# Moving the last block's two merge additions from GpSimd to VectorE, and a weight split behind two low parts

**Trace summary.** One profiled execution on the slowest core, in us unless ns is written; L12 is line 12 of the kernel. 1 busy time (PEld: TensorE's weight loads), 2 busy tenths in 40 slices (PEclk: granted clock), 3 DMA queues, 4 the chain that ended last, 5 costly groups with the idle time before them and its releaser, 6 DMA issues.

```text
span 386.6 us, 6651 instructions; the slowest of 8 cores (384.6 to 386.6 us)
## 1 busy us (share of the span) xinstructions
PE 371.0 (96%) x2691; PEld 348.4 (90%) x2691; DVE 256.5 (66%) x365; ACT 208.4 (54%) x353; POOL 25.9 (7%) x38
## 2 busy tenths in 40 slices
PE   7989999999999999998999999999999999999990
PEld 6989999999899999998999988998889988999870
DVE  2778999878777656999756754477436765377534
ACT  3785944866468544435445943564436643465420
POOL 0041100002000003561000000000000000000000
PEclk9999999999999999999999999999999999999996
DMA  7999565355354545356756577355864577455303
GB/s 206 307 296 298 189 204 167 110 163 158 115 164 151 157 143 192 124 170 180 243 172 210 158 229 204 126 196 182 241 195 127 199 213 213 129 193 184 108 1 109
DMA packets 18926, 68.88 MB, mean 178 GB/s; under 512 B 2192, under 2 KB 2320, under 8 KB 18896
## 3 DMA queue, kind: packets, MB, share of 16 engines
q1 hardware_dynamic: 18576, 67.77, 56.1%
q0 software_dynamic: 320, 0.69, 0.6%
HBM read 66.72 MB, written 1.05 MB: 175 GB/s over the span
## 4 chain that ended last, share of the span: by engine, by line
issue 55%; PE 35%; DVE 3%; DMA 2%; POOL 2%; ACT 0%; POOLq 0%; DVEq 0%; SPq 0%
PE PS L224 9%; PE PS L225 8%; PE PS L226 8%; DMA XW<-xw 2%; PE PS L267 1%; POOL z_raw L1186 1%; PE PS L261 1%; PE PS L263 1%; PE PS L262 1%; DVE z_raw L1064 1%; POOL z_raw L1184 1%; PE PS L292 1%; DVE M_lo L1070 1%; PE PS L293 1%; PE PS L294 1%
## 5 line engine op out<-in xcount | busy, mean ns | idle before, releaser
L765 DVE TENSOR_TENSOR W_lo<-RAW,W_hi 128x1024 fp32r<-128x1024 f32 x116 | 145.0, 1253 | 33.5 <-ACT W_hi L530 33.1
L530 ACT ACTIVATE W_hi<-RAW 128x1024 fp32r<-128x1024 f32 x116 | 122.2, 1054 | 82.6 <-PE PS L513 42.9
L224 PE MATMUL PS<-H_hi,W_hi 128*128 128x256 f32 (+1 forms) x496 | 142.8, 288 | 0.0
L225 PE MATMUL PS<-H_lo,W_hi 128*128 128x256 f32 (+1 forms) x496 | 141.3, 285 | 0.0
L226 PE MATMUL PS<-H_hi,W_lo 128*128 128x256 f32 (+1 forms) x496 | 141.2, 285 | 0.0
L224 PEld LDWEIGHTS PS<-H_hi,W_hi 128*128 128x128 f32 x496 | 95.6, 193 | 2.9 <-issue 2.3
L225 PEld LDWEIGHTS PS<-H_lo,W_hi 128*128 128x128 f32 x496 | 95.7, 193 | 0.1
L226 PEld LDWEIGHTS PS<-H_hi,W_lo 128*128 128x128 f32 x496 | 95.7, 193 | 0.0
L1099 DVE TENSOR_TENSOR XW<-XW 128x256 f32<-128x256 f32 x32 | 13.6, 425 | 35.9 <-ACT XW L732 35.9
L732 ACT ACTIVATE XW<-PS 128x256 f32<-128x256 f32 x32 | 12.3, 383 | 35.8 <-PE PS L226 35.5
L511 PE MATMUL PS<-W_hi,M_hi 128*128 128x512 f32 x64 | 24.9, 389 | 0.0
(11 more groups left out here) (173 smaller groups left out, 545.1 us busy)
## 6 DMA issues: line engine op xcount, KB each, us to landing
RAW<-weights SPq DMA_DIRECT2D x116, 512.0 KB, 4.1
XW<-xw SPq DMA_DIRECT2D x3, 832.0 KB, 11.6
mem_x<-memT SPq DMA_DIRECT2D x2, 512.0 KB, 13.6
yT<-G SPq DMA_DIRECT2D x4, 256.0 KB, 3.5
XW<-xw SPq DMA_DIRECT2D x1, 864.0 KB, 6.3
C<-small SPq DMA_DIRECT2D x1, 640.0 KB, 9.6
XW<-XW POOLq DMA_DIRECT2D x4, 128.0 KB, 7.8
mem_x<-gfin SPq DMA_DIRECT2D x1, 512.0 KB, 5.9
```

The lines of the kernel that those rows point to most:

```text
L224: pe.matmul(out, wh, hi, start=start, stop=False, skip_group_check=shared)
L225: pe.matmul(out, wh, lo, start=False, stop=False, skip_group_check=shared)
L530: act.activation(W_hi[s % W_SLOTS][:], RAW[s % RAW_SLOTS][:], ACT.Copy).then_inc(sig["w_hi"], 1)
L765: dve.tensor_tensor(lo[:], raw, f32(hi[:]), ALU.subtract).then_inc(sig["w_lo"], 1)
```

**Timings so far.**

- median of 3 runs: 388.67 us (388.19 to 388.72)
- profiled execution, its own time: 388.47 us
- its span, slowest core (core 0): 386.6 us (all cores 384.6 to 386.6)
- TensorE matmuls busy: 371.0 us, 96%
- VectorE, ScalarE, GpSimd busy: 256.5 us (66%), 208.4 us (54%), 25.9 us (7%)
- TensorE's waits from 165 us to the end: 1.2 us once for M_lo of L1070, 0.3 us once for W_lo of L765
- GpSimd busy between 176 and 180 us: 0.00 us

**Task.**

```
gates  = sigmoid(h @ w_gate + b_gate)                 # three gates per channel
merged = gates[0] * (o_a @ wb_a) + gates[1] * (o_b @ wb_b) + gates[2] * (o_m @ wb_m)
x = x + merged @ w_out
hf = rms_norm(x)
x = x + square(relu(hf @ w_ff1)) @ w_ff2              # then a last rms_norm
```

**Patch.** The last block's (m = 7) two additions are done by VectorE, right behind its `terms`, with a semaphore of their own. The low parts of blocks 6 and 7 both stand in front of the last `split_lo` of the stage (the W_lo of the third w_out strip), where only the one of block 6 stood before. GpSimd's loop and ScalarE's wait are fitted to that.

```diff
 # ScalarE
             for m in range(BRANCH):
                 split_hi(BRANCH0 + m + W_SLOTS)
-                act.wait_ge(sig["merged_sum"], 2 * m + 2)
+                if m < BRANCH - 1:
+                    act.wait_ge(sig["merged_sum"], 2 * m + 2)
+                else:
+                    act.wait_ge(sig["last_sum"], 2)
                 act.activation(M_hi[:, m * T:(m + 1) * T], term[m % 2][:, 0:T], ACT.Copy, scale=0.5)\
                     .then_inc(sig["merged_hi"], 1)
 # VectorE
+            def last_sums(m):
+                t3 = term[m % 2]
+                dve.wait_ge(sig["term_ready"], m + 1)
+                dve.tensor_tensor(t3[:, 0:T], t3[:, 0:T], t3[:, T:2 * T], ALU.add).then_inc(sig["last_sum"], 1)
+                dve.wait_ge(sig["last_sum"], 1)
+                dve.tensor_tensor(t3[:, 0:T], t3[:, 0:T], t3[:, 2 * T:3 * T], ALU.add).then_inc(sig["last_sum"], 1)
+
             terms(0)
             split_lo(BRANCH0 + LO_AHEAD)
-            for m in range(1, BRANCH):
+            for m in range(1, BRANCH - 1):
                 terms(m)
                 merged_low(m - 1)
                 split_lo(BRANCH0 + m + LO_AHEAD)
+            terms(BRANCH - 1)
+            last_sums(BRANCH - 1)
+            merged_low(BRANCH - 2)
             merged_low(BRANCH - 1)
+            split_lo(BRANCH0 + BRANCH - 1 + LO_AHEAD)
 # GpSimd
-            for m in range(BRANCH):
+            for m in range(BRANCH - 1):
                 t3 = term[m % 2]
                 pool.wait_ge(sig["term_ready"], m + 1)
```

More of the change, by code:

```diff
@@ L161, in build @@
             scored masked row_max neg_max shifted exp_done den_done rden_done p_ready turned probsT_copied pv_done o_hi o_ready
-            gate_ready term_ready merged_sum merged_hi merged_ready
+            gate_ready term_ready merged_sum last_sum merged_hi merged_ready
             x1_ready hf_hi hf_ready x1_turned x1_copied x1_sum x1_ms r2_ready
```

**Forecast.** The prediction took TensorE to bound the kernel where the change acts. Its sum was 1.2 us less, perhaps 0.1 lost at the tie, taking 388.67 to 387.5 us, with a range of 387.1 to 388.3.

**Outcome.** About level: a run takes 0.29% less time than it did.

The changed kernel takes 387.31 us (median of 11 runs) against 388.54 us for the kernel before, timed beside it (median of 11). The ratio is 0.9971, with a 95% interval of 0.9958 to 0.9984, which on 388.54 us is 1.13 us less (0.6 to 1.6). Timed again later in the same way it gave 0.9974 (0.9961 to 0.9986).

A forecast was written before the change was run, and what follows sets the result against it.

The forecast's parts named there:

- The low part is late because of the split in front of it and because of GpSimd's sums: Last merged block: M_lo is late because GpSimd does two sums and VectorE puts a 1.76 us split before the subtraction.
- TensorE's wait for that low part falls from 1.22 us to 0 to 0.2: Eighth k of the first w_out strip: TensorE's wait for M_lo of block 7 goes from 1.22 us to 0 or 0.2.
- Two additions of 0.42 us with 0.04 between: VectorE behind the products of block 7: two additions of 0.42 us, handover of 0.04 each, end at about 174.6.
- The split shrinks from 1.76 to 1.23 us as GpSimd is idle: Moved split on VectorE: starts at about 175.5, takes 1.23 us instead of 1.76 beside idle GpSimd; W_lo at about 176.7.
- A tie at the third strip between its W_lo and TensorE, perhaps 0.1 us lost: Third w_out strip: W_lo is there at about 176.7, TensorE needs it at 176.8; perhaps 0.1 us lost.
- What is taken off reaches the end: After the handover to the w_out strips: no later TensorE wait is listed, so what is taken off should reach the end.
- The way to the other side, additions of 0.8 us and a split of 1.76: VectorE additions take 0.8 us each, split stays 1.76; W_lo at about 178.2, third strip 0.2 us later, time 388.9 us.

**Why the prediction was right.**

It foresaw 387.5 us, in a range of 387.1 to 388.3, from one wait taken away; the kernel took 387.31 us. The main cause of the gain is that TensorE hardly stands still any more for the low part of the last merged block. Before, 1.37 us were lost to it between two matmuls of the first w_out strip pair (the list of waits has 1.22); in the changed kernel it is 0.14 us. Of these 1.23 us 0.93 are still there when the third strip starts, and 0.90 at the last matmul of the kernel, on every one of the eight cores; the measured gain of 1.13 us (0.6 to 1.6) holds that. That 1.13 lies nearer to the 1.1 to 1.2 us that were foreseen than to the 0.90 of the traces is chance within that interval: one step of the sum was off, as told below.

- *The low part is late because of the split in front of it and because of GpSimd's sums.* Right, and both are needed. With the new order alone, on a core at full clock, the wait was 0.70 us and the third strip came 0.21 us sooner than before; with the sums alone on VectorE it came 0.39 us sooner; with both 0.93 us.
- *TensorE's wait for that low part falls from 1.22 us to 0 to 0.2.* Right: 0.14 us by the gap between the matmuls, 0.18 us as the wait of the weight load.
- *Two additions of 0.42 us with 0.04 between.* They took 0.42 and 0.43 with 0.04 between. M_lo of block 7 was foreseen 2.9 us behind the start of the products and was there after 2.83.
- *The split shrinks from 1.76 to 1.23 us as GpSimd is idle.* It took 1.22. With four additions put on GpSimd that nobody needs, the same operations of VectorE took 0.72 to 0.83 us instead of 0.42, and the split 1.63. The Trainium skill, page "SBUF — State Buffer", section "Who interferes with whom", states that a VectorE instruction with two SBUF inputs contends with a GpSimd instruction that reads SBUF, for ports that are locked and not shared out, and that one with at most one SBUF input does not (outside the two-port modes). The traces agree: the products, with one input in SBUF and one in PSUM, took 0.94 us both beside a GpSimd addition (at 172.70 us in the kernel before) and beside an idle GpSimd (at 156.76 us there). VectorE's held-up operations ended 0.29 us behind the recorded end of GpSimd's addition while they need 0.42 themselves, so by the rows they overlap by 0.13 us; rows of VectorE that follow each other overlap by about 0.08 us too, so little can be read from that.
- *A tie at the third strip between its W_lo and TensorE, perhaps 0.1 us lost.* This is the step that was mis-sized. It looked at the split only. Behind it VectorE has the addition of the residual, and the third strip waits for that addition too, as it writes into the bank that the addition reads. In the changed kernel the last matmul ahead of the strip started at 175.37 and the strip was due 0.12 us behind it; the split ended at 175.39, in time, but the addition only at 175.73, and the strip started at 175.78, 0.29 us late. The wait of its weight load is put down to that addition. So the term was 0.29, not 0 to 0.1, and the sum 0.93 instead of 1.1 to 1.2. It was the same on all eight cores.
- *What is taken off reaches the end.* Right. From the products of the last block to the last matmul of the kernel it took 203.43 us before and 202.53 after, to 0.02 us on every core. With the low part held back so that TensorE waited 3.1 us, the time rose by about 4.5 us over the changed kernel, in two executions, and the last matmul came 4.1 to 5.2 us later on four cores: the whole wait, and beside it, on core 0, some 1.4 us from a stretch of about 3.4 us at a granted clock of 0.50.
- *The way to the other side, additions of 0.8 us and a split of 1.76.* It needed a busy GpSimd; made so, the operations came to 0.72 to 0.83 and 1.63, so the sizes were not far off, and the third strip then came 5.60 us behind the products, later than the 5.29 us of the kernel before; but nothing in the changed kernel keeps GpSimd busy there.

With one part of the change alone, the timed ratios (1.0012 for the new order, 1.0011 for the sums on VectorE, each uncertain by about 0.25%) could not show gains of 0.2 to 0.4 us. Their shares are read from one core's trace each and are shown as waits, not as times of the whole kernel.

**What to carry to other kernels.**

When a change takes a wait away from the bounding engine, follow that engine to its next two or three waits and list all that each of them needs: the work that was moved behind has pushed something else back, here an addition that frees a PSUM bank. Ask for the waits of the weight loads beside those of the matmuls: the matmuls' list of the changed kernel had neither the 0.14 us nor the 0.29 us that were lost, the weight loads' had both. Where one result is late for two reasons, price them together; here, at the third strip, the new order alone gave 0.21 us, the sums on VectorE alone 0.39, and both together 0.93. And where VectorE and GpSimd work side by side on SBUF, count VectorE's operations with two SBUF inputs at the durations of the rows with GpSimd active (0.72 to 0.90 us instead of 0.42), and moving GpSimd's last work away gives that back as well.

**What was unexpected about the hardware.**

- A stop of 3.1 us cost more than 3.1 us. With the low part held back by three subtractions, the granted clock of TensorE on core 0 fell to 0.50 (1.2 GHz) about 2 us after work had begun again, and was back at 1.00 from 184 us. On seven of the eight cores it fell, on core 4 already before the matmuls began again (0.61 from 175 to 176 us, first matmul at 176.33); core 7, with the same wait of 3.1 us, kept 1.00 from 175 to 185 us. The stop of 1.22 us in the kernel before left the clock at 1.00 from 170 to 200 us. The Trainium skill, page "TensorE: Matmul & The Clock Gate", Part 1, has 1.2 GHz as the state behind idleness and 2.4 GHz as the busy one; the levels 0.50 and 1.00 in these rows agree.
- Two chips gave different answers to the same question. On one, TensorE had a granted clock of 1.00 from 165 to 180 us on core 0 and a low part that came late cost time; on the other most cores had 0.81 for long parts of it, and the same low part held back by 0.84 us left no wait on three of eight cores and 0.13 to 0.45 us on the others.
- Back-to-back additions of GpSimd kept their 0.79 us although VectorE's operations of 0.42 us ran at their seams. An addition of GpSimd that began while a split of VectorE was under way took 1.60 us instead of 0.80. In the changed kernel, core 0:

```profile
169.74 1.75 DVE L768 TENSOR_TENSOR W_lo<-RAW,W_hi 128x1024 fp32r<-128x1024 f32 x1
170.49 1.60 POOL L1200 TENSOR_TENSOR z_raw<-z_raw 128x256 f32<-128x256 f32 x1
```
